# Eight-core hybrid attention layer: weight pieces ahead of the key/value up projection in tiles 1 to 6 of x

## The diff under test

In tiles 1 to 6 TensorE runs the pieces first and `up(t - 1)` after them. Tile 7 keeps the old order. On ScalarE the high part of the second half of the next tile, `x_high(t + 1, 1)`, now stands ahead of `up_out(t - 1)`, which copies the values and squares the keys; on VectorE `x_low(t + 1, 1)` stands ahead of `key_sum(t - 1)`, which sums those squares. GpSimd's list is as before.

```diff
 # ScalarE, VectorE
                 latent_out(t)
+                if t + 1 < TT:
+                    x_high(("x", t + 1, 1))
                 if t >= 1:
                     up_out(t - 1)
-                if t + 1 < TT:
-                    x_high(("x", t + 1, 1))
...
                 latent_norm(t)
+                if 2 <= t + 1 < TT:
+                    x_low(("x", t + 1, 1))
                 if t >= 1:
                     key_sum(t - 1)
-                if 2 <= t + 1 < TT:
-                    x_low(("x", t + 1, 1))
 # TensorE
-                if t >= 1:
-                    up(t - 1)
                 if t == 1:
                     pe.wait_ge(x_lo_ready, UNIT[("o", 0, 1)] + 1)
+                if t == TT - 1:
+                    up(t - 1)
                 for n in range(STEP[t], STEP[t + 1]):
                     piece(n)
+                if 1 <= t < TT - 1:
+                    up(t - 1)
```

## The program it belongs to

```python
h = rms_norm(x, g_in)                       # x: 1024 tokens x 2048
proj = h @ w_in                             # q, k, v, gates, latents b_cq and b_ckv, b_kr, ...
# window attention with sinks on a_q, a_k, a_v -> out_a
qb  = rms_norm(b_cq, b_g_cq) @ b_w_q_up
kvb = (rms_norm(b_ckv, b_g_ckv) @ b_w_kv_up)   # the up projection, of all 1024 tokens
kb_nope = rms_norm(kvb[..., :128], b_g_k_nope); vb = kvb[..., 128:]
# latent attention over all chunks up to the query's -> out_b
# cross attention to 256 memory tokens -> out_m
y = x + concat([out_a * silu(gA), out_b * silu(gB), out_m * silu(gM)]) @ w_o
```

## Where the time went without the edit

| | before |
|---|---|
| time, median of 3 (lowest, highest) | 467.93 us (467.19, 469.47) |
| profiled execution: span of its slowest core, core 3 | 489.3 us (cores 472.7 to 489.3) |
| mean granted TensorE clock, die 0 / die 1 | 0.836 / 0.851 |
| PE busy | 419.4 us (86%) |
| DVE busy | 323.6 us (66%) |
| ACT busy | 229.8 us (47%) |
| POOL busy | 203.2 us (42%) |
| chain that ended last | PE 49%, POOL 20%, DMA 10%, issue 7%, DVE 5%, ACT 3% |

### Profiler output for the unedited kernel

How to read it: one execution, slowest core, us unless ns; L and a number is a source line. 1 busy time by engine, 2 the same in 40 slices (tenths; PEclk the granted TensorE clock), 3 DMA queues, 4 the chain that set the end, 5 groups by cost and what they waited for, 6 DMA issues and landing times.

```text
span 489.3 us, 6249 instructions; the slowest of 8 cores (472.7 to 489.3 us)
## 1 busy us (share of the span) xinstructions
PE 419.4 (86%) x1832; PEld 342.2 (70%) x1832; DVE 323.6 (66%) x362; ACT 229.8 (47%) x339; POOL 203.2 (42%) x184
## 2 busy tenths in 40 slices
PE   0797978799479999969847899899999999889995
PEld 0786867687469989757525568868877888677673
DVE  1867795978655385698888930656466656495674
ACT  3764423335434354639801460433454666464652
POOL 2779786877788463399991000110000102020000
PEclk9875989699968888876875787688877788778889
DMA  7989727154614341897811132023454547968893
GB/s 186 305 214 302 239 68 214 44 158 164 153 43 130 129 142 74 255 284 247 245 45 43 53 121 86 1 86 129 129 173 130 168 134 225 310 213 280 289 302 144
DMA packets 22497, 81.44 MB, mean 166 GB/s; under 512 B 2752, under 2 KB 2880, under 8 KB 22208
## 3 DMA queue, kind: packets, MB, share of 16 engines
q1 hardware_dynamic: 22320, 81.02, 53.4%
q10 hardware_dynamic: 144, 0.02, 0.0%
HBM read 79.98 MB, written 1.05 MB: 166 GB/s over the span
## 4 chain that ended last, share of the span: by engine, by line
PE 49%; POOL 20%; DMA 10%; issue 7%; DVE 5%; ACT 3%; SPq 2%; POOLq 1%; ACTq 0%; DVEq 0%
PE ps L1338 12%; PE ps L1339 11%; PE ps L1340 11%; DMA w_raw<-in_w 7%; POOL sq L529 5%; DMA x_raw<-in_xT 3%; POOL sq L515 3%; POOL rr L544 3%; POOL xs L536 3%; PE ps L1551 2%; POOL ss L542 2%; PE ps L1525 2%; PE ps L1596 1%; PE ps L1524 1%; PE ps L1594 1%
## 5 line engine op out<-in xcount | busy, mean ns | idle before, releaser
L947 DVE TENSOR_TENSOR w_lo<-w_raw,w_hi 128x1024 fp32r<-128x1024 f32 x119 | 165.5, 1408 | 55.1 <-ACT w_hi L641 53.7
L641 ACT ACTIVATE w_hi<-w_raw 128x1024 fp32r<-128x1024 f32 x119 | 123.1, 1055 | 55.1 <-DMA w_raw<-in_w 44.4
L1338 PE MATMUL ps<-w_hi,own_hi 128*128 128x512 f32 (+1 forms) x144 | 63.4, 440 | 6.3 <-DVE w_lo L947 6.3
L542 POOL TENSOR_SCALAR ss<-ss 128x1 f32<-128x1 f32 (+6 forms) x37 | 17.4, 469 | 107.8 <-DVE ss L997 55.0
L1338 PE MATMUL ps<-kvr_hi,x_hi 128*128 128x320 f32 x128 | 46.6, 364 | 18.0 <-DVE kvr_lo L958 15.0
L1340 PE MATMUL ps<-w_lo,own_hi 128*128 128x512 f32 (+1 forms) x144 | 60.4, 419 | 0.0
L1339 PE MATMUL ps<-w_hi,own_lo 128*128 128x512 f32 (+1 forms) x144 | 60.4, 419 | 0.0
L631 POOL TENSOR_TENSOR attn<-attn,gate 128x512 f32<-128x512 f32 x4 | 7.9, 1970 | 96.7 <-DVE attn L1160 71.1
L1339 PE MATMUL ps<-kvr_hi,x_lo 128*128 128x320 f32 x128 | 44.5, 348 | 0.0
L1340 PE MATMUL ps<-kvr_lo,x_hi 128*128 128x320 f32 x128 | 44.5, 347 | 0.0
L1338 PEld LDWEIGHTS ps<-kvr_hi,x_hi 128*128 128x128 f32 x128 | 28.9, 226 | 20.4 <-issue 20.2
(11 more groups left out here) (254 smaller groups left out, 835.2 us busy)
## 6 DMA issues: line engine op xcount, KB each, us to landing
w_raw<-in_w SPq DMA_DIRECT2D x119, 512.0 KB, 5.0
x_raw<-in_xT SPq DMA_DIRECT2D x16, 512.0 KB, 5.1
kvr_raw<-in_w_kvr SPq DMA_DIRECT2D x4, 640.0 KB, 11.3
mem_raw<-in_memT SPq DMA_DIRECT2D x4, 512.0 KB, 8.7
own_raw<-in_xoT SPq DMA_DIRECT2D x2, 512.0 KB, 14.9
up_raw<-in_w_kv_up SPq DMA_DIRECT2D x1, 1024.0 KB, 12.5
x_nat<-in_x SPq DMA_DIRECT2D x1, 1024.0 KB, 9.9
out_y<-y SPq DMA_DIRECT2D x4, 256.0 KB, 4.1
```

The source lines that it names most:

```text
L542: steps.did(g.tensor_scalar(ss[0:rows_, a:b], ss[0:rows_, a:b], 1.0 / width, EPS, ALU.mult, ALU.add))
L641: a.activation(w_hi[:, n % SPLIT, :], w_raw[:, n % RAW, :], ACT.Copy).then_inc(hi_ready, 1)
L947: v.tensor_tensor(w_lo[:, n % RAW, :], w_raw[:, n % RAW, :], w_hi[:, n % SPLIT, :].bitcast(F32), ALU.subtract).then_inc(lo_ready, 1)
L1338: mm(out, a_hi, b_hi, start=start, stop=False)
```

## Forecast, written ahead of the run

The prediction took GpSimd, not TensorE, to bound the first 140 us: 467.9 + 4.8 = 472.7 us, less a little for freed waits, gives 472 us, 8 times in 10 between 464.5 and 479 us.

## On the chip

The kernel now needs 2.8% more time.

The changed kernel takes 481.5 us (median of 4; 479.62 to 484.32), 2.8% more than before (468.7 us in the four runs timed with it): the ratio is 1.0281, with a 95% interval of 1.0231 to 1.0331.

What follows compares the result with a forecast made beforehand.

Steps and rivals of the forecast that it cites:

- GpSimd sets the pace in the first tiles, and a TensorE that comes earlier only waits longer: First 140 us of the span: GpSimd, not TensorE, bounds the tiles; TensorE waits 10.8 us for its sums of squares.
- The 8.0 us of waits for the turned latent are freed, but some of the pieces lack their low parts: TensorE's four waits for the latent's low part, 8.0 us, go; some pieces lack low parts that VectorE makes later.
- The key sum comes 1.2 us later in each of tiles 1 to 4, 4 x 1.21 = 4.8 us: GpSimd's path, tiles 1 to 4: the low part of x ahead of the key sum adds 4.8 us.
- The later up projection can add a microsecond or two in a tile: A tile where the up projection, not ScalarE's latent copy, becomes the last input: a microsecond or two more.
- In tiles 5 and 6 TensorE itself is the limit, neither gain nor loss: Tiles 5 and 6: TensorE itself is the limit, so neither gain nor loss is expected.
- Everything moves along behind the tiles: Behind the tiles of x: everything moves along; no further term in the sum.
- The strongest way to the other side: TensorE's freed waits outweigh the key sum's delay: half of 8.0 us gives 464 us; faster by over 0.5%, chance 0.22.

Runs made afterwards that it cites:

- second profile: The kernel before, unchanged, run once more for a second trace: 472.4 us in its one run.

## Afterwards

### Why the prediction got the side right and the size wrong

The forecast was a slower kernel, 472 us with 464.5 to 479 us as the range; it took 481.5 us. The main cause of the loss is that the up projection (latents to keys and values) now ends behind the pieces (the matmuls of streamed weights), so the sum of the key squares, or key sum, is late, and GpSimd, VectorE and then TensorE stand behind it in their ordered lists. With GpSimd's next sum of x moved ahead of the root of the keys, and the normalization of the compressed queries ahead of the key sum, the changed kernel took 471.75 us, 0.14% over before instead of 2.8%, with an interval that holds no change; part of that, 0.9 points, the same two moves also give the kernel before. What the lists lose by standing for the late key sum is thus some 1.8 points; with the moves in both kernels the change still costs 1.1%, and what that consists of was not tried.

That the side came out right is partly luck: of the 4.8 us that it rests on 1.2 us were there, and most of the loss arose where the forecast put nothing. In what follows the mark of a tile is the start of TensorE's sum of squares for it, and the lag is how much later a kernel reaches it than the kernel before, counted from the mark of tile 1; before is its second profile.

- *GpSimd sets the pace in the first tiles, and a TensorE that comes earlier only waits longer.* This held. The waits for its sums in tiles 2 to 5 rose from 9.1 us (three waits) to 13.5 us (five).
- *The 8.0 us of waits for the turned latent are freed, but some of the pieces lack their low parts.* This held: between 40 and 205 us the wait for the latent fell from 10.5 us to nothing, and that for the weights' low parts rose from 0.9 to 9.0 us, so most of what was freed was lost again.
- *The key sum comes 1.2 us later in each of tiles 1 to 4, 4 x 1.21 = 4.8 us.* The delay was there, the cost was not. With the new order on ScalarE and VectorE alone (the low part of x ahead of the key sum), TensorE's left as it was, GpSimd waited 2.17 us instead of 1.04, but its next operation fell from 1.03 to 0.19 us, as it no longer overlapped the low part of x. The term is 4 x 0.29 = 1.2 us, which is also the lag measured at tile 5; the kernel took 0.2% more, with an interval that holds no change.
- *The later up projection can add a microsecond or two in a tile.* The right mechanism, in the wrong tiles. In tiles 2 and 4 GpSimd waited 2.17 us, as with the new order of ScalarE and VectorE alone; in tiles 1 and 3 it waited 2.8 and 1.2 us more. With the change in tiles 1 to 4 alone the kernel took 0.8% more, and tile 5 was 3.0 us late, 1.8 us of that beyond the order's 1.2.
- *In tiles 5 and 6 TensorE itself is the limit, neither gain nor loss.* This is the step that failed. There GpSimd's wait for the key sum went from 0 to 8.20 us and from 1.04 to 4.52 us, the compressed queries were normalized late, and TensorE waited 3.8 us to turn them. The lag grew by 6.4 us between the marks of tiles 5 and 7; with the change in tiles 1 to 4 alone it grew by 0.6 us there. The wait also cost clock: from 170.3 to 173.3 us, right behind it, TensorE was granted 0.51 of full speed, the level of 1.2 GHz, and from the turning of the queries to the mark of tile 6 it took 5.3 us against 4.35 us before, where it was granted 0.85. TensorE had been the limit there because its helpers were ahead of it; the change took that lead away. In tile 5 of before the up projection started at 145.20 us and gave way to the first piece at 147.96 us, 2.8 us before ScalarE came to copy it (150.72 us): it had that much slack. The pieces now put ahead of it run from 149.25 to 161.9 us in the changed kernel, 12.7 us.
- *Everything moves along behind the tiles.* Nearly: 9.3 us of lag at the mark of tile 7 became 11.6 us at the end in the profiles. Where the last 2.3 us arise was not tried.

The strongest way to the other side, that freed waits of TensorE are worth more than the delay, did not come about: no gain shows at any mark.

### What to carry to other kernels

Moving work behind other work costs nothing only up to the slack of its first reader: in tile 5 here 2.8 us stood against 12.7 us of pieces, and the slack could be read from the first trace of before as well (2.6 us). An engine that is the limit of a stretch because others are ahead of it doesn't stay its only limit when they are held up, so follow the delayed result through every list that waits for it, and ask what stands behind the wait. Where a result must come late, move what doesn't need it ahead of it: that brought the changed kernel from 2.8% to 0.14% over before, though the same moves also make the kernel before 0.9% faster.

### What the runs showed of the hardware

A wait and the operation behind it have to be read as one. In tile 2 GpSimd's 128x4 scaling lasts 0.19 us when VectorE is quiet (the kernel with the new order on ScalarE and VectorE alone), and 1.03 us when it starts inside VectorE's 1.21 us subtraction of two SBUF operands (the kernel before), ending 0.05 us behind it. From its start to that of the next operation it is 1.18 us against 0.34 us. The Trainium skill has the rule for it in "SBUF — State Buffer", section "Who interferes with whom": a VectorE instruction with two SBUF inputs contends with a GpSimd instruction that reads SBUF, and the lock on their shared ports is exclusive. By that rule the small operation waits for the whole of the large one, and the traces agree: 82.96 against 82.91 us in tile 2.
